# Bias table read per query from DRAM, and f32 value and key weights in long lines on the row tiles' queue

## The diff under test

The value and key weights become an input of their own, laid out on the host so that each partition's 4096 f32 values are one line. SyncE loads them among the row tiles, and ScalarE and GpSimd cast one half each to bf16. The prompt's bias is a function of query minus key alone: two products make a table of 16 heads x 383 offsets, ScalarE copies it out and writes it to DRAM, and one transfer reads it back with query p beginning at offset p. In SBUF the keys then stand in reverse, so VectorE reads the bias backward when it adds it to the logits, and the sink is copied into place 255. SyncE no longer waits for the weights between tiles; key projections come in pieces of 256 rows; the gain row's copy goes from ScalarE to VectorE; w_conv is sent after the bias read. Below is the diff, without blank lines.

```diff
--- before.py
+++ after.py
@@ -61,6 +61,8 @@
     cv = din("cv", [NSEQ, 128, 256])
     sc = din("sc", [NSEQ * 2, 1024])
     w_in = din("w_in", [D, DIN])
+    w_vk = din("w_vk", [2, 128, 4096])
     w_conv = din("w_conv", [3, 1024])
     w_co = din("w_co", [1024, D])
     w_ao = din("w_ao", [1024, D])
@@ -87,6 +89,9 @@
     vs_out = dout("vs", [NSEQ, 128, 256])
     cns_out = dout("cns", [NSEQ * 2, 1024])
+    btab = nc.dram_tensor("btab", [16, 384], F32, kind="Internal").ap()
     SB_BYTES = 212480
     stack = ExitStack()
     with stack:
...
@@ -166,8 +171,10 @@
         g_row = at(KB(136), [D], F32)
         ones = at(KB(144), [128], F32)
         lt_h = at(KB(74), [8, 128], BF16)
-        lt_l = at(W0 + 5 * 8192, [8, 128], BF16)
+        lt_l = at(KB(70), [8, 128], BF16)
+        btab_sb = at(KB(72), [384], F32)
+        raw = [at(W0 + (2 + 2 * i) * 8192, [4096], F32) for i in range(2)]
         L2 = KB(120)
         ubuf = at(L2, [TP + 2], F32)
...
@@ -262,7 +270,9 @@
         v_setup = sem("v_setup")
         n_sq, n_rs, n_xb, n_tp, n_ev0, n_ev1 = (sem("n_" + n) for n in ("sq", "rs", "xb", "tp", "ev0", "ev1"))
         b_mm, b_cp, g_lt = sem("b_mm"), sem("b_cp"), sem("g_lt")
-        g_one, p_g, a_g = sem("g_one"), sem("p_g"), sem("a_g")
+        st_bt, ld_bias, v_snk = sem("st_bt"), sem("ld_bias"), sem("v_snk")
+        g_one, p_g, v_g = sem("g_one"), sem("p_g"), sem("v_g")
+        ld_raw, g_cast, a_cast = [sem("ld_rawv"), sem("ld_rawk")], sem("g_cast"), sem("a_cast")
         p_st, v_st, p_k, a_k, v_k, v_v, a_kvo, a_q, v_z, g_z = (sem(n) for n in ("p_st", "v_st", "p_k", "a_k", "v_k", "v_v", "a_kvo", "a_q", "v_z", "g_z"))
         p_cc, p_ch, a_cc, a_t1, v_hal, v_u, v_s1, v_s2, v_a, v_uo = (sem("cv_" + n) for n in ("cc", "ch", "ac", "t1", "hal", "u", "s1", "s2", "a", "uo"))
         v_cst = sem("v_cst")
@@ -308,14 +318,12 @@
         G3 = [(0, 512), (512, 512), (1024, 128)]
-        E3 = [(0, 512), (512, 512), (1024, 256)]
-        HEAD = {-1: [("b", r) for r in range(4)], 0: [("b", 4), ("b", 5)], 1: [("b", 6), ("b", 7)],
-                2: [("b", 8), ("v", 0)], 3: [("v", 1), ("v", 2)], 4: [("v", 3)], 5: [("k", 0), ("v", 4)],
-                6: [("k", 1), ("v", 5)], 7: [("v", 6)], 8: [("k", 2), ("v", 7)],
-                9: [("k", 3), ("k", 4), ("k", 5), ("v", 8), ("v", 9)]}
+        HEAD = {-1: [("b", 0)], 0: [("b", 1)], 1: [("v", 0)], 2: [("v", 1)], 3: [("v", 2), ("k", 0), ("k", 1)],
+                4: [("v", 3), ("k", 2), ("k", 3)], 5: [("v", 4)], 6: [("v", 5), ("k", 4), ("k", 5)], 7: [("v", 6)],
+                8: [("v", 7), ("k", 6), ("k", 7)], 9: [("v", 8), ("k", 8), ("k", 9), ("v", 9)]}
         head_bank, head_read = {}, []
         for i in range(-1, 10):
             for kind, n in HEAD[i]:
@@ -365,31 +373,37 @@
                     e.wait_ge(n_xb, i - NX + 1)
                 e.dma_start(out=xt[i % NX], in_=x_ext[i * 128:(i + 1) * 128, :]).then_inc(x_in[i % NX], 16)
+            def raw_load(i):
+                e.dma_start(out=raw[i], in_=w_vk[i]).then_inc(ld_raw[i], 16)
             e.dma_start(out=g_row[0:1], in_=g_mix).then_inc(c_g, 16)
             e.dma_start(out=rel[0:33], in_=rel_ext).then_inc(c_rel, 16)
             e.dma_start(out=tt[0:33], in_=ttab).then_inc(c_tt, 16)
             e.dma_start(out=tr[0:33], in_=trev).then_inc(c_tr, 16)
-            x_load(0)
             e.dma_start(out=ident_f, in_=ident_d).then_inc(c_id, 16)
             e.dma_start(out=sink_bc, in_=bcast_rows(sinks, 128)).then_inc(c_sk, 16)
+            x_load(0)
             e.dma_start(out=hsel, in_=hsel_d).then_inc(c_hs, 16)
             e.dma_start(out=hmask, in_=hmask_d).then_inc(c_hm, 16)
             x_load(1)
-            e.wait_ge(w_in_sem[W_V], 16)
-            for i in range(2, 5):
-                x_load(i)
-            e.wait_ge(w_in_sem[W_K], 16)
+            raw_load(0)
+            x_load(2)
+            raw_load(1)
+            x_load(3)
+            x_load(4)
             e.wait_ge(p_g, 1)
             for i in range(5, 10):
                 x_load(i)
+            e.wait_ge(n_xb, 6)
+            e.dma_start(out=sct[0:32], in_=sc).then_inc(c_sc, 16)
+            e.wait_ge(st_bt, 16)
+            e.dma_start(out=bias_p, in_=bass.AP(btab.tensor, 0, [[1, 128], [384, 16], [1, 256]])).then_inc(ld_bias, 16)
             for j in range(3):
                 e.dma_start(out=wcv[:, j, :], in_=w_conv[j:j + 1, :].rearrange("o (c p) -> p (o c)", p=128),
                             allow_slow_non_contiguous=True).then_inc(c_wcv, 16)
-            e.wait_ge(n_xb, 6)
-            e.dma_start(out=sct[0:32], in_=sc).then_inc(c_sc, 16)
             e.wait_ge(a_kvo, 1)
             e.dma_start(out=knp_out, in_=kvo[0][:, 0:256]).then_inc(st_kvo, 16)
             e.dma_start(out=vnp_out, in_=kvo[0][:, 256:512]).then_inc(st_kvo, 16)
@@ -460,18 +474,20 @@
                                 in_=cv[q].rearrange("p (i u d) -> p i u d", i=2, u=2)[:, :, u, :]).then_inc(ld_v[q % NVB], 16)
             e.memset(ones[0:1], 1.0).then_inc(g_one, 1)
-            load(W_V, w_in, 0, KC, V0, 256)
             e.memset(lt_h[0:33].bitcast(F32), 0.0).then_inc(g_lt, 1)
             e.memset(lt_l[0:33].bitcast(F32), 0.0).then_inc(g_lt, 1)
             e.wait_ge(v_setup, 23)
             e.memset(vz.rearrange("p t i u c -> p (t i u c)").bitcast(F32), 0.0).then_inc(g_z, 1)
             e.memset(kz.rearrange("p i u t -> p (i u t)").bitcast(F32), 0.0).then_inc(g_z, 1)
-            e.wait_ge(x_in[3], 16)
-            load(W_K, w_in, 0, KC, K0, 256)
+            for i in range(2):
+                e.wait_ge(ld_raw[i], 16)
+                e.tensor_copy(out=wslots[i][:, 2048:4096], in_=raw[i][:, 2048:4096]).then_inc(g_cast, 1)
             e.wait_ge(x_in[9 % NX], 16 * 2)
-            e.wait_ge(b_mm, 9)
+            e.wait_ge(g_cast, 2)
+            e.wait_ge(a_cast, 2)
             for qp in range(4):
                 load(W_Q + qp, w_in, 0, KC, Q0 + qp * 256, 256)
@@ -556,12 +572,9 @@
             head = 0
-            def bias_chunk(bk, r):
-                for sl in range(32):
-                    s = r * 32 + sl
-                    for j, rl_ in enumerate((rel_h, rel_l)):
-                        ins = e.matmul(bk[:, sl * 16:(sl + 1) * 16], lhsT=tt_b[0:33, 255 - s:255 - s + 128],
-                                       rhs=rl_[0:33, :], start=(j == 0), stop=(j == 1))
+            def bias_table(bk):
+                for j, rl_ in enumerate((rel_h, rel_l)):
+                    ins = e.matmul(bk[0:16, 0:383], lhsT=rl_[0:33, :], rhs=tt_b[0:33, :], start=(j == 0), stop=(j == 1))
                 ins.then_inc(b_mm, 1)
             def bias_sample(bk):
@@ -581,20 +594,22 @@
                 head += 1
                 bk = bank(head_bank[kind, n])
                 if kind == "b":
-                    if n < 8:
-                        bias_chunk(bk, n)
+                    if n == 0:
+                        bias_table(bk)
                     else:
                         bias_sample(bk)
                 elif kind == "k":
                     if n == 0:
-                        wait_load(W_K)
-                    e0, ne = E3[n // 2]
+                        e.wait_ge(g_cast, 2)
+                        e.wait_ge(a_cast, 2)
+                    e0, ne = n // 2 * 256, 256
                     e.wait_ge(n_ev0, (e0 + ne) // 128)
                     e.wait_ge(n_ev1, (e0 + ne) // 128)
                     group(bk[:, 0:ne], [(wk(W_K, KC)[:, k, n % 2 * 128:(n % 2 + 1) * 128], xnT[:, k, e0:e0 + ne]) for k in range(KC)]).then_inc(p_k, 1)
                 else:
                     if n == 0:
-                        wait_load(W_V)
+                        e.wait_ge(g_cast, 1)
+                        e.wait_ge(a_cast, 1)
                     e.wait_ge(n_ev0, n + 1)
                     e.wait_ge(n_ev1, n + 1)
                     if n >= 8:
...
@@ -697,8 +712,8 @@
                     e.wait_ge(a_q, 4 * m + 2)
                 if s == 0:
                     e.wait_ge(v_setup, 26)
-                    e.wait_ge(a_k, 6)
-                    e.wait_ge(v_k, 6)
+                    e.wait_ge(a_k, 10)
+                    e.wait_ge(v_k, 10)
                     e.wait_ge(v_z, 1)
                 if s >= 2:
                     e.wait_ge(v_t, s - 1)
@@ -920,7 +935,9 @@
         def _(e):
             def square(i):
                 e.wait_ge(x_in[i % NX], 16 * (i // NX + 1))
-                e.activation(out=xjunk, in_=xt[i % NX], func=AF.Square, accum_out=stat[:, i:i + 1]).then_inc(n_sq, 1)
+                if i >= 3:
+                    e.wait_ge(n_tp, i - 2)
+                e.activation(out=xn_b[i % 3], in_=xt[i % NX], func=AF.Square, accum_out=stat[:, i:i + 1]).then_inc(n_sq, 1)
                 e.wait_ge(n_sq, i + 1)
                 e.activation(out=stat[:, i:i + 1], in_=stat[:, i:i + 1], func=AF.Sqrt, scale=1.0 / D, bias=EPS).then_inc(n_rs, 1)
...
@@ -946,16 +963,28 @@
             e.wait_ge(c_rel, 16)
```

(58 more changed lines are left out.)

## The program it belongs to

```python
def decoder_layer(x, conv_prev, k_win, v_win, rel_bias, ...):
    xn = rms_norm(x, g_mix)
    z = xn @ w_in                       # B | C | h | q | k | v | gate_conv | gate_attn
    ...
    u = c_gate * h_conv
    conv_out, conv_state = short_conv(u, conv_prev, w_conv)
    y_conv = (b_gate * conv_out) @ w_conv_out
    attn = prompt_attention(q, k, v, rel_bias, sinks)      # or sample_attention with the cached window
    y_attn = attn @ w_attn_out
    merged = sigmoid(gate_c) * y_conv + sigmoid(gate_a) * y_attn
    h = x + merged @ w_o
    hn = rms_norm(h, g_ffn)
    return h + (silu(hn @ w_gate) * (hn @ w_up)) @ w_down

def window_attend(q, k, v, dist, valid, rel_bias, sinks):  # blocks of 128 queries, 256 keys
    s = einsum(q, k) * HEAD_DIM ** -0.5
    s = where(valid, s + rel_bias[t5_bucket(dist)], -inf)  # the bias depends on query minus key alone
    m = maximum(max(s), sink)
    p = exp(s - m)
    return (p / (sum(p) + exp(sink - m))) @ v
```

## Baseline

| what | value |
|---|---|
| time, median of 3 | 1951.87 us (1949.92 to 1952.86) |
| the profiled execution's own time | 1949.52 us |
| span of its slowest core | 1948.0 us |
| spans of cores 0, 2, 4, 6 | 1948.0, 1945.8, 1946.4, 1945.9 us |
| spans of cores 1, 3, 5, 7 | 1939.0, 1938.6, 1937.2, 1938.0 us |
| PE busy | 1904.1 us (98%) |
| DVE, ACT, POOL busy | 728.6, 363.2, 175.4 us |
| chain that ended last | PE 93%, DMA 4% |
| granted clock, mean over the cores | 0.995 to 0.997 |

### One profiled run, no edit

The page is one execution under the profiler, slowest core; times in us unless marked ns, Lnnn a source line. Parts: engine busy times, 40 slices in busy tenths (PEclk is TensorE's granted clock), DMA queues, the critical chain, the costliest instruction groups (busy, mean ns, idle before and its releaser), DMA issues.

```text
span 1948.0 us, 30747 instructions; the slowest of 8 cores (1937.2 to 1948.0 us)
## 1 busy us (share of the span) xinstructions
PE 1904.1 (98%) x11933; PEld 993.8 (51%) x12128; DVE 728.6 (37%) x1407; ACT 363.2 (19%) x862; POOL 175.4 (9%) x201
## 2 busy tenths in 40 slices
PE   7899999999999999999999999999999999999997
PEld 6655555545555555444554545454545454544443
DVE  5446788622222222134115151515152423333236
ACT  3455455411111111122000001000000000000023
POOL 1221220100000010000000000000000000000000
PEclk9899999999999999999999999999999999999999
DMA  7995534555555594939485353535354453626324
GB/s 157 203 150 63 72 43 68 63 71 66 65 65 66 65 108 66 257 62 146 69 126 76 55 87 44 87 44 87 45 86 58 72 74 57 87 44 91 52 65 163
DMA packets 228888, 166.84 MB, mean 86 GB/s; under 512 B 34245, under 2 KB 213127, under 8 KB 224969
## 3 DMA queue, kind: packets, MB, share of 16 engines
q0 software_dynamic: 200448, 123.74, 48.5%
q1 hardware_dynamic: 28298, 41.11, 7.9%
HBM read 273.75 MB, written 14.03 MB: 148 GB/s over the span
## 4 chain that ended last, share of the span: by engine, by line
PE 93%; DMA 4%; issue 1%; ACT 1%; DVE 0%; DVEq 0%; SPq 0%; ACTq 0%; POOL 0%; POOLq 0%
PE psum L553 79%; PE psum L650 11%; DMA arena<-w_o 2%; DMA arena<-w_in 2%; DMA arena<-x_ext 1%; PE psum L735 1%; PE psum L707 1%; PE psum L724 1%; PE psum L623 0%; ACT arena L1011 0%; DVE arena L1460 0%; ACT arena L923 0%; PE psum L779 0%; PE psum L761 0%; PE psum L771 0%
## 5 line engine op out<-in xcount | busy, mean ns | idle before, releaser
L553 PE MATMUL psum<-arena 128*128 128x512 bf16 (+3 forms) x9331 | 1594.6, 331 | 20.1 <-ACT arena L929 8.7
L553 PEld LDWEIGHTS psum<-arena 128*128 128x128 bf16 x9488 | 816.8, 98 | 795.2 <-issue 14.6
L1427 DVE TENSOR_TENSOR arena<-arena,psum 128x512 bf16<-128x512 f32 (+1 forms) x132 | 73.1, 554 | 590.5 <-PE psum L553 590.5
L1435 DVE TENSOR_TENSOR arena<-arena,psum 128x512 f32<-128x512 f32 x360 | 246.4, 687 | 74.9 <-PE psum L553 74.2
L650 PE MATMUL psum<-arena 128*128 128x512 bf16 x986 | 230.3, 378 | 2.1 <-issue 0.2
L1083 ACT ACTIVATE arena<-psum 128x512 f32<-128x512 f32 (+1 forms) x132 | 64.8, 491 | 895.8 <-PE psum L553 895.7
L650 PEld LDWEIGHTS psum<-arena 128*128 128x128 bf16 x1024 | 95.0, 97 | 98.1
L1369 DVE TENSOR_TENSOR arena<-arena,psum 128x512 f32<-128x512 f32 (+1 forms) x48 | 26.6, 555 | 253.6 <-PE psum L553 253.6
L1056 ACT ACTIVATE arena<-psum 128x512 f32<-128x512 f32 (+1 forms) x96 | 47.1, 490 | 322.0 <-PE psum L553 322.0
L444 POOL DMA_DIRECT2D arena<-w_g x22 | 25.2, 1146 | 699.2 <-PE psum L553 699.2
L444 POOL DMA_DIRECT2D arena<-w_in x38 | 39.5, 1044 | 522.0 <-PE psum L553 333.6
(11 more groups left out here) (137 smaller groups left out, 687.4 us busy)
## 6 DMA issues: line engine op xcount, KB each, us to landing
arena<-w_in POOLq DMA_DIRECT2D x22, 1024.0 KB, 17.6
arena<-w_g POOLq DMA_DIRECT2D x22, 1024.0 KB, 10.1
arena<-w_u POOLq DMA_DIRECT2D x22, 1024.0 KB, 14.3
arena<-w_d POOLq DMA_DIRECT2D x22, 1024.0 KB, 8.3
arena<-x_ext SPq DMA_DIRECT2D x19, 1024.0 KB, 13.0
arena<-w_in POOLq DMA_DIRECT2D x16, 768.0 KB, 10.6
arena<-w_o POOLq DMA_DIRECT2D x8, 1024.0 KB, 36.0
y<-arena SPq DMA_DIRECT2D x8, 1024.0 KB, 3.9
```

Of the source, the lines that this page charges most:

```text
L553: ins = e.matmul(out, lhsT=l, rhs=r, start=(k == 0), stop=(k == last))
L1427: e.tensor_tensor(out=guT[j % 2][:, mi, r0:r0 + w], in0=sgl[it % NSG][:, 0:w], in1=bank((gate_bank[it] + 1) % 8)[:, 0:w], op=ALU.mult).the ...
L1435: e.tensor_tensor(out=hs, in0=hs, in1=bank(down_bank[g]), op=ALU.add).then_inc(v_dn, 1)
```

## Timing with the edit

The kernel now needs 0.62% less time.

The changed kernel took 1938.81 us (median of 4 runs, 1937.85 to 1939.22), the kernel before 1950.95 us beside it (the three executions of the table of before and one more): 12.1 us less, a ratio of 0.9938 with a 95% interval of 0.9926 to 0.995. It is faster on both, by 7 to 12 us.

What follows compares the result with a forecast made beforehand. TensorE was taken to bound the kernel (busy 98% of the span), except at the transfer-bound start. Queries starting near 76 instead of 97 us give 21 us, less 2 for contention: 1951.9 - 19 = 1933 us, range 1926 to 1942.

Steps and rivals of the forecast that it cites:

- the start is bound by transfers: Start of the kernel: the chain runs through value weights 20.25 us, key weights 13.96 us and the next row tile 6.09 us.
- The removed bias products alone: Start of the kernel: 1024 bias products fill time in which TensorE waits; removing only them gains 1 to 3 us.
- The last row tile at 50 to 60 us: Start, transfers: 14 MB down one queue without waits; last tile lands at 50 to 60 us, against about 65.5 us before.
- The unbroken run from 33 us to 76 us: TensorE before the queries: the same 40 us of work plus about 3 us, starting near 33 us and ending near 76.
- the 27 and 35 us forecast: Start, weights: value weights usable near 27 us and key weights near 35 us.
- all of the head's gain reaches the end: From the queries on everything shifts: 97 less 76 is 21 us, less 2 us for contention, so 19 us.
- The reversed bias read at no cost: VectorE's bias additions, 64 of 0.7 us: the reversed operand is no slower, as VectorE has slack there.

## Review

### Why the prediction was right in direction and too large in size

The forecast was 1933 us, 19 us less, with a range of 1926 to 1942 us; the time was 1938.8 us, 12.1 us less.

**What made the kernel faster** is that the value and key weights come as f32 lines in the row tiles' own queue, and no row tile waits for them. With that part alone the kernel took 1941.9 us against 1948.5 us; with the bias table alone it took 1949.1 us, the same as before. The whole change took off 12.1 us on one chip and 7.3 us on another. The new order of the head's projections and the key pieces of 256 rows went with the f32 lines in every run and were not tried apart. TensorE's unbroken work begins sooner, and the query projections start at 83.9 us and not at 97.1 us on core 0.

**That the start is bound by transfers: right.** Before, the chain went through the value weights (20.25 us), the key weights (13.96 us) and the row tile held back behind them (6.09 us). After the change no weight transfer stands in it. It is not the removed waits by themselves: with the converting transfers kept and the waits taken out, the kernel took 1953.6 us, slower than before, as the key weights landed only near 60 us while the row tiles, and behind them the bias read, filled the engines. As an f32 line in the row tiles' queue they are there at 31.6 us. The page "DMA: Bandwidth & Descriptors" of the Trainium skill, section "Queues, rings and completion order", says that each engine takes turns between its queues a packet at a time. The trace agrees in kind: between 5 and 61 us of that run the converting queue had 4577 packets of 0.5 KB and the row queue 3770 of 3.3 KB, so the former moved 2.33 MB beside 12.45 MB.

**The removed bias products alone, put at 1 to 3 us: nothing by themselves.** They were 512 and not 1024, 14.5 us of TensorE, and stood in time in which it waited for tiles anyway; with the bias table in their place and the old transfers kept, the time did not fall (at most by 1.4 us, by the interval). Beside the early weights they are worth about 3 us of the head: the last core ends it at 87.5 us with the products and at 84.6 us without. How much of that is in the time is open, as these two kernels ran on different chips.

**The last row tile at 50 to 60 us: right.** It was there when the query weights were sent, at 53.5 us.

**The unbroken run from 33 us to 76 us: wrong, and this is the term that was mis-sized.** It went from 39.5 to 83.9 us. The value weights were usable at 23.0 us and the key weights at 33.5 us, sooner than the 27 and 35 us forecast, but the start was taken from the weights alone. A projection also needs its row tile, and tile 3, in the queue behind both 2 MB lines, was there at 34 us and took 5.5 us more to be squared, scaled and handed to TensorE: the start is 6.5 us late. The run's length was 1.4 us more than the 43 us taken, and its first products explain that: after the pause before tile 3 the tile's transposes and the 48 products behind them lasted 2.0 us more than later ones of their kind. With the key line sent behind tile 3 its transposes came 5.0 us sooner on core 0. Of that 1.5 us was left after new waits of 1.7 and 1.8 us, and the first products gave back 1.6 us by running at the later rate. The last core's head ended at 81.5 us and not at 84.3 us, and side by side on one chip the kernel took 1935.6 us and not 1940.9 us; the trace with the longer time also has a pause of 2.8 us at 120 us that stays unexplained.

**That all of the head's gain reaches the end: nearly, for the slowest core.** Core 0 won 13.2 us in the head and 11.7 us in its span (1948.0 to 1936.3 us), so that 1.5 us were lost behind it where the forecast took off 2 us. Core 1 won 7.6 us in the head and 3.8 us in its span; its wait for the output projection's weights rose from 0.7 to 2.5 us. The time is the slowest core's, and its partner no longer runs well ahead.

**The reversed bias read at no cost: right.** The addition lasts 692 ns in the median before and after, and the strided read of the bias, 14.3 us from issue to landing, was there at 62 us, before its first use at 85 us.

### What to carry to other kernels

Write down for each item of work all that it needs, and in which place of the queue each of these comes: a line of weights ahead of a row tile delays that tile (here by 5.0 us, where the line takes some 6 us at 340 GB/s). Waits between transfers of two queues may look like pure loss and still protect the small-packet queue (taking them out alone cost 4.6 us), so take them out together with the transfer that they protect. Work removed from an engine that waits gives nothing until what it waits for comes sooner; test the parts of a double change one by one.

### What the runs showed of the hardware that was not expected

- In the kernel before, one of two neighbouring cores was ahead: the head ended at 89.2 to 90.7 us on cores 1, 3, 5 and 7 and at 94.2 to 96.2 us on cores 0, 2, 4 and 6; in other executions the roles within a pair were swapped. It was there too with the bias table alone, where the row tiles wait for converting transfers as well (three of the four pairs, 87.5 to 88.7 us against 92.7 to 93.6 us), but gone with the transfers in one queue (81.7 to 84.6 us over all eight) and also with the converting transfers kept and only the waits taken out (95.5 to 97.6 us). So in these traces it goes with the waits and not with the converting transfer. Why one core of a pair is served first was not tried.
- A converting transfer beside a busy row queue was slowed to half its rate or less: the key weights (1 MB in bf16) landed 27 us after the value weights, where they took 12.9 to 14.0 us when the row tiles were held back.
- A product of 16 columns took 27 ns: 208 of them lasted 5.71 us. The Trainium skill's page "TensorE: Matmul & The Clock Gate", section "Wait — 56ns, not 53.3ns?", has a floor of about 25 ns from start to start however small the product; the trace agrees.
- Between 30 and 40 us of the changed kernel, in which TensorE was busy for 4.89 us of ten and stood still for 5.1 us on end, the granted clock on core 0 was 0.67 on average, and 0.82 between 40 and 50 us, means between the levels of 1.2 and 2.4 GHz. With the bias products put back TensorE was busy for 7.3 to 8.4 us of the first ten, and the clock was 1.00 on seven of eight cores in both stretches (0.83 on the eighth in the second). In the changed kernel the first 48 products of 256 columns lasted 6.61 us and later ones 5.40 us, so the lower clock cost about 1.2 us there; on core 5, whose clock was 1.00 between 40 and 50 us, the same 48 lasted 5.41 us. Products were also slow where the record says 1.00: 16 of 256 columns took 3.39 us at 23.5 us and 1.91 us later, which stays unexplained.
